# A hybrid SSD and attention encoder layer on eight cores: the last convolution tile takes its blocks in reverse, and own pieces and y's gating move under the last tiles

**Trace summary.** One profiled execution on the slowest core, in us unless ns is written; L12 is line 12 of the kernel. 1 busy time (PEld: TensorE's weight loads), 2 busy tenths in 40 slices (PEclk: granted clock), 3 DMA queues, 4 the chain that ended last, 5 costly groups with the idle time before them and its releaser, 6 DMA issues.

```text
span 602.4 us, 8587 instructions; the slowest of 8 cores (593.4 to 602.4 us)
## 1 busy us (share of the span) xinstructions
PE 569.9 (95%) x2776; PEld 466.9 (77%) x2776; DVE 467.3 (78%) x597; ACT 341.4 (57%) x401; POOL 96.3 (16%) x89
## 2 busy tenths in 40 slices
PE   4989999999898999999999999999969999999995
PEld 2688887888686888888888878887857676888884
DVE  2988999769886666666686786779799987899893
ACT  3655355663734544454454673486579547787771
POOL 2000000753331041400221501041140000000000
PEclk9889999999999999999999999999999989999999
DMA  8953015654204113112136456337499998999970
GB/s 240 314 175 106 1 40 171 73 175 31 75 8 63 36 37 71 35 36 69 33 145 208 115 202 198 116 109 277 118 339 333 345 340 274 335 324 326 344 274 35
DMA packets 22157, 98.56 MB, mean 164 GB/s; under 512 B 2466, under 2 KB 2786, under 8 KB 16354
## 3 DMA queue, kind: packets, MB, share of 16 engines
q1 hardware_dynamic: 19730, 93.79, 46.3%
q10 hardware_dynamic: 2384, 4.23, 5.8%
HBM read 97.45 MB, written 0.56 MB: 163 GB/s over the span
## 4 chain that ended last, share of the span: by engine, by line
PE 72%; DVE 13%; DMA 5%; issue 5%; ACT 3%; DVEq 0%; SPq 0%; ACTq 0%
PE ps L1308 11%; PE ps L1309 10%; PE ps L1310 10%; PE ps L1316 9%; PE ps L1317 8%; PE ps L1319 8%; DMA wraw<-wp 4%; PE ps L1418 3%; DVE cacc L943 2%; DVE llo L1180 2%; PE ps L1565 2%; PE ps L1432 2%; DVE wlo L924 2%; DMA xr<-xt 2%; DVE xr L902 1%
## 5 line engine op out<-in xcount | busy, mean ns | idle before, releaser
L1308 PE MATMUL ps<-h_all,whi 128*128 128x512 f32 (+1 forms) x336 | 134.9, 401 | 1.1 <-DVE craw L953 1.1
L1310 PE MATMUL ps<-h_all,wlo 128*128 128x512 f32 (+1 forms) x336 | 131.4, 391 | 0.0
L1309 PE MATMUL ps<-h_all,whi 128*128 128x512 f32 (+1 forms) x336 | 131.3, 391 | 0.0
L943 DVE SCALAR_TENSOR_TENSOR cacc<-praw,cols_sb,cacc 128x1024 f32<-128x1024 f32 x80 | 107.6, 1345 | 9.8 <-ACT cacc L578 1.5
L1180 DVE TENSOR_TENSOR llo<-lraw,lhi 128x2048 fp32r<-128x2048 f32 x45 | 100.9, 2287 | 8.2 <-ACT lhi L773 8.0
L924 DVE TENSOR_TENSOR wlo<-wraw,whi 128x1024 fp32r<-128x1024 f32 x76 | 97.0, 1312 | 12.6 <-ACT whi L536 12.2
L536 ACT CAST whi<-wraw 128x1024 fp32r<-128x1024 f32 x76 | 78.0, 1047 | 24.9 <-DMA wraw<-wp 23.2
L773 ACT CAST lhi<-lraw 128x2048 fp32r<-128x2048 f32 x45 | 84.1, 1910 | 7.3 <-PE ps L1319 4.7
L1308 PEld LDWEIGHTS ps<-h_all,whi 128*128 128x128 f32 x336 | 64.0, 190 | 15.8 <-issue 3.9
L1310 PEld LDWEIGHTS ps<-h_all,wlo 128*128 128x128 f32 x336 | 63.9, 190 | 13.0
L1309 PEld LDWEIGHTS ps<-h_all,whi 128*128 128x128 f32 x336 | 64.1, 191 | 12.0
(11 more groups left out here) (234 smaller groups left out, 970.5 us busy)
## 6 DMA issues: line engine op xcount, KB each, us to landing
lraw<-wp SPq DMA_DIRECT2D x45, 1024.0 KB, 12.3
wraw<-wp SPq DMA_DIRECT2D x76, 512.0 KB, 5.3
seg<-cum_d ACTq DMA_DIRECT2D x16, 256.0 KB, 5.7
xr<-xt SPq DMA_DIRECT2D x4, 640.0 KB, 14.0
xr<-xt SPq DMA_DIRECT2D x4, 384.0 KB, 6.4
post<-post SPq DMA_DIRECT2D x2, 512.0 KB, 9.2
x_res<-x_own SPq DMA_DIRECT2D x1, 512.0 KB, 13.3
out<-result SPq DMA_DIRECT2D x2, 256.0 KB, 2.1
```

What stands on the lines that cost most here:

```text
L943: ins = ve.scalar_tensor_tensor(dst[:], src[:, :, j:j + CHUNK], w(j), dst[:], ALU.mult, ALU.add)
L1308: te.matmul(dst, wh[:, w], cols_(h_hi, k), start=k == 0, stop=False, skip_group_check=True)
L1309: te.matmul(dst, wh[:, w], cols_(h_lo, k), start=False, stop=False, skip_group_check=True)
L1310: ins = te.matmul(dst, wl[:, w], cols_(h_hi, k), start=False, stop=k == KT - 1, skip_group_check=True)
```

**Timings so far.**

- median of 3 runs: 604.16 us (603.78 to 605.28)
- the profiled execution's own time: 603.99 us
- its span on the slowest core: 602.4 us (the cores: 593.4 to 602.4)
- PE busy: 569.9 us, 95%
- DVE busy: 467.3 us, 78%
- ACT busy: 341.4 us, 57%
- DMA: 98.56 MB, mean 164 GB/s
- chain that ended last: PE 72%, DVE 13%, DMA 5%, issue 5%, ACT 3%

**Task.**

```python
h = rmsnorm(x, pre_mix_norm)
z, xBC, dtf_raw, dtb_raw, q, k, v, gate_a, gate_b = _split_cols(h @ w_in, IN_SIZES)
xBC = silu(depthwise_conv(xBC, conv_w, conv_b))             # 5 taps over the sequence of 1024
xs, Bm, Cm = _split_cols(xBC, (2048, 512, 512))
y = bidirectional_ssd(xs, dt_f, dt_b, A_f, A_b, Bm, Cm) + D_skip[:, None] * xs
y = rmsnorm(y * silu(z), ssd_norm)
y_ssd = y @ w_ssd_proj
y_attn = windowed_gqa(q, k, v, attn_sink) @ w_attn_proj
mix = (sigmoid(gate_a) * y_ssd + sigmoid(gate_b) * y_attn) @ w_out
x = x + rmsnorm(mix, post_mix_norm)
g, u = _split_cols(rmsnorm(x, pre_ffn_norm) @ w_ffn_in, (2816, 2816))
x = x + rmsnorm((silu(g) * u) @ w_ffn_out, post_ffn_norm)
```

**Modification.**

- All 40 own pieces now stand between tiles 13 and 18 (4, 4, 8, 8, 8, 8 of them), so none is left behind tile 19; the order is z, the second gate, attention, the first gate.
- The last tile multiplies block 1 first and block 0 last. h is laid out by blocks, so block 1's half of h comes free in the middle of the last tile; the landing buffers of the late pieces are set out anew (10 in place of 9), and each load waits for its own buffer alone.
- y is gated in three parts; 12 of its 16 transposes, with their high and low parts, move under tiles 18 and 19, two come behind the first piece of the SSD projection and two last. y's high and low parts lie in other buffers.
- ScalarE and VectorE convert late pieces 0 to 3 inside the last tile's step, ahead of that tile's second copy (ScalarE) and of its convolution (VectorE).
- Behind tile 19 the pieces 0 to 3 of the SSD projection run ahead of the last tile's turn, and 4 to 7 between state, y's parts and the last transposes.
- Where h is written, the columns that cross the border of the two blocks take two instructions in place of one.

```diff
@@ -97,8 +97,10 @@
         (MID, END)[_j][5 + 2 * _u] += [("turn_p", _u, _j)]
 MID[13] += [("turn_o",)]
 POST = [[] for _ in range(STEPS)]
-_own = [("zg", _j, _k) for _j in range(4) for _k in range(KT)] + [("attn", _k) for _k in range(KT)]
-for _i, _n in ((13, 4), (14, 4), (15, 8), (16, 4), (17, 4), (18, 8), (19, 8)):
+ZG_ORDER = (0, 1, 3, 2)
+_own = [("zg", _j, _k) for _j in ZG_ORDER[:3] for _k in range(KT)] + [("attn", _k) for _k in range(KT)]
+_own += [("zg", ZG_ORDER[3], _k) for _k in range(KT)]
+for _i, _n in ((13, 4), (14, 4), (15, 8), (16, 8), (17, 8), (18, 8)):
     POST[_i], _own = _own[:_n], _own[_n:]
...
@@ -115,6 +117,19 @@
 LEAD = RING1 - 1
 
 
+def blocks(i):
+
+    return (1, 0) if i == STEPS - 1 else (0, 1)
+
+
+Y_TURNS = ((0, 4, 3, 1), (4, 8, 4, 1), (8, 12, 3, 1), (12, 14, 0, 2), (14, 16, 1, 3))
+
+
+def y_turn_of(t):
+
+    return next(g for g, (a, b, _, _) in enumerate(Y_TURNS) if a <= t < b)
+
...
 NP2 = len(LATE)
-RAW2, RING2 = 9, 5
+RAW2, RING2 = 10, 5
 LEAD2 = RING2 - 1
...
-    wraw = [at(f"wraw{j}", [P, 1024], ring + j * 4 * K) for j in range(RAW1)]
-    ring_hi = ring + RAW1 * 4 * K
-    whi = [at(f"whi{j}", [P, 1024], ring_hi + j * 4 * K, F32R) for j in range(RING1)]
-    wlo = [at(f"wlo{j}", [P, 1024], ring + j * 4 * K, F32R) for j in range(RAW1)]
+    raw_at = [ring + (j - (NP1 - 1) - 1) % RAW1 * 4 * K for j in range(RAW1)]
+    hi_at = [ring + (RAW1 + (j - (NP1 - 1)) % RING1) * 4 * K for j in range(RING1)]
+    wraw = [at(f"wraw{j}", [P, 1024], raw_at[j]) for j in range(RAW1)]
+    whi = [at(f"whi{j}", [P, 1024], hi_at[j], F32R) for j in range(RING1)]
+    wlo = [at(f"wlo{j}", [P, 1024], raw_at[j], F32R) for j in range(RAW1)]
 
     r4 = room(2 * KT * L * 4)
-    h_all = at("h_all", [P, 2, KT, L], r4, F32R)
-    h_hi, h_lo = h_all[:, 0], h_all[:, 1]
...
     lraw = [at(f"lraw{j}", [P, 2048], off) for j, off in enumerate(landing)]
     llo = [at(f"llo{j}", [P, 2048], off, F32R) for j, off in enumerate(landing)]
-    lhi = [at(f"lhi{j}", [P, 2048], off, F32R) for j, off in enumerate(slots[5:8] + slots[11:13])]
-    y_hi = at("y_hi", [P, XT, CHUNK], r3, F32R)
-    y_lo = at("y_lo", [P, XT, CHUNK], r3c, F32R)
+    lhi = [at(f"lhi{j}", [P, 2048], off, F32R) for j, off in enumerate(highs)]
+    y_hi = at("y_hi", [P, XT, CHUNK], r5, F32R)
+    y_lo_at = [r1 + 16 * K + t * 512 for t in range(8)] + [r1 + 24 * K + 512 + t * 512 for t in range(7)] + [r1 + 36 * K]
+    y_lo = [at(f"y_lo{t}", [P, CHUNK], off, F32R) for t, off in enumerate(y_lo_at)]
     y_attn = at("y_attn", [P, D], r2 + 8 * K)
     merged = at("merged", [P, D], r2 + 12 * K)
     junk = at("junk", [P, D], r2 + 16 * K)
...
+
+        return h_all[:, 0, hl, k, OWN * CHUNK:(OWN + 1) * CHUNK]
+
+    def slot_free(eng, off):
+
+        if off == r3:
+            eng.wait_ge(S("conv_done"), STEPS)
+        elif off in in_h[1]:
+            eng.wait_ge(S("blk_done"), STEPS)
+        elif off in in_h[0]:
+            eng.wait_ge(S("piece_done"), NP1)
+        else:
+            over = [n for n in range(NP1 - RAW1, NP1) if off <= raw_at[n % RAW1] < off + 8 * K]
+            over += [n for n in range(NP1 - RING1, NP1) if off <= hi_at[n % RING1] < off + 8 * K]
+            eng.wait_ge(S("piece_done"), max(over) + 1)
+
...
@@ -373,20 +416,17 @@
                 piece(n)
 
 
-            sp.wait_ge(S("piece_done"), PIECE["tile", STEPS - 1] + 1)
-
             def late(m):
-                if m >= RAW2:
+                if m < RAW2:
+                    slot_free(sp, landing[m])
+                else:
                     sp.wait_ge(S("late_done"), m - RAW2 + 1)
-                if m == 5:
-                    sp.wait_ge(S("piece_done"), NP1)
                 sp.dma_start(lraw[m % RAW2][:], wp2_d[m]).then_inc(S(f"l_landed{m % RAW2}"), 16)
             for m in range(NP2):
                 late(m)
                 if m == LPIECE["ffn", 0, 2]:
-                    sp.wait_ge(S("y_squared"), 3)
+                    sp.wait_ge(S("late_done"), LPIECE["out", 0])
                     sp.dma_start(x_res[:], xres_d).then_inc(S("x_res_landed"), 16)
-                    sp.wait_ge(S("late_done"), LPIECE["out", 0])
                     for j in range(2):
                         sp.dma_start(post[j][:], post_d[j:j + 1, :].to_broadcast((P, D))).then_inc(S("post_landed"), 16)
...
+                if first:
+                    act.wait_ge(S("blk_done"), i + 1)
                 else:
                     act.wait_ge(S("piece_done"), PIECE["tile", i] + 1)
-                if b == 0 and i == 1:
+                if first and i == 1:
                     act.wait_ge(S("dt_turned"), 1)
-                if b == 0 and i >= 2:
+                if first and i >= 2:
                     act.wait_ge(S("conv_done"), i - 1)
                 sc.copy(praw[i % 2][:, b * JB:(b + 1) * JB, PAD:PAD + CHUNK], tiles_4(ps[:, b, :])).then_inc(S("tile_in"), 1)
 
...
@@ -750,9 +808,18 @@
                 fill(MID[i])
                 if pair_prep(i) is not None:
                     decay_exp(pair_prep(i))
+                if i == STEPS - 2:
+                    y_high(range(8))
+                if i == STEPS - 1:
+                    late_hi(0)
+                    late_hi(1)
                 if q is not None and q + 1 < PAIRS:
                     seg_load(q + 1)
-                tile_move(i, 1)
+                if i == STEPS - 1:
+                    y_high(range(8, 12))
+                    late_hi(2)
+                    late_hi(3)
+                tile_move(i, blocks(i)[1])
                 middle_tap(i)
                 if i == SUM_DT:
                     seg_load(0)
...
                               ).then_inc(S(f"{name}_root"), 1)
-            for t in range(8):
-                y_high(t)
+            late_hi(4)
+            y_high((12, 13))
+            square_y(0, 0, D)
+            square_y(1, D, (PAIRS - 1) * 256)
             tile_silu(STEPS - 1)
-            late_hi(0)
             decay_exp(PAIRS - 1)
             root_table()
-            late_hi(1)
+            late_hi(5)
             state_move(PAIRS - 1)
-            late_hi(2)
-            late_hi(3)
-            for t in range(8, 12):
-                y_high(t)
-            square_y(0, 0, D)
-            square_y(1, D, (PAIRS - 1) * 256)
-            for m in range(4, 8):
-                late_hi(m)
+            late_hi(6)
+            late_hi(7)
             square_y(2, (PAIRS - 1) * 256, INNER)
-            for t in range(12, 16):
-                y_high(t)
+            y_high((14, 15))
             late_hi(8)
             root(3, "y")
             for m in range(9, XT // 2 + LEAD2):
...
@@ -1042,6 +1091,25 @@
                 dve.wait_ge(S("seg_done"), q + 1)
                 ve.tensor_tensor(seg[:, 0], seg[:, 0], seg[:, 1], ALU.min).then_inc(S("arg_done"), 1)
 
+            def gate_y(c0, c1):
+
+                dve.wait_ge(S("zg_done"), 2)
+                ve.tensor_tensor(y[:, c0:c1], y[:, c0:c1], z_sb[:, c0:c1], ALU.mult).then_inc(S("y_gated"), 1)
+
+            def y_low(ts):
+                for t in ts:
+                    g = y_turn_of(t)
+                    dve.wait_ge(S("y_hi_done"), Y_TURNS[g][1])
+                    ve.scalar_tensor_tensor(y_lo[t][:], ps[:, Y_TURNS[g][2], (t % 4) * P:(t % 4 + 1) * P],
+                                            cols[:, COL_SSD + t:COL_SSD + t + 1], y_hi[:, t, :].bitcast(F32), ALU.mult, ALU.subtract
+                                            ).then_inc(S("y_lo_done"), 1)
+
+            def late_lo(m):
+                if m < NP2:
+                    dve.wait_ge(S("l_hi_done"), m + 1)
+                    ve.tensor_tensor(llo[m % RAW2][:], lraw[m % RAW2][:], lhi[m % RING2][:].bitcast(F32), ALU.subtract
+                                     ).then_inc(S("l_lo_done"), 1)
+
             def y_pair(q):
 
                 dve.wait_ge(S("y_done"), q + 1)
...
@@ -1159,14 +1224,30 @@
                 fill(MID[i])
                 if q is not None:
                     y_pair(q)
+                if i == STEPS - 3:
+                    gate_y(0, (PAIRS - 2) * 256)
+                if i == STEPS - 2:
+                    dve.wait_ge(S("piece_done"), PIECE["attn", KT - 1] + 1)
+                    dve.wait_ge(S("zg_done"), 3)
+                    ve.tensor_tensor(halves(y_attn[:]), ps[:, 6:8, :], halves(gate[:, 1, :]), ALU.mult).then_inc(S("y_attn_done"), 1)
                 if pair_prep(i) is not None:
                     decay_min(pair_prep(i))
+                if i == STEPS - 2:
+                    y_low(range(8))
+                if i == STEPS - 1:
+                    late_lo(0)
+                    late_lo(1)
+                    y_low(range(8, 12))
+                    late_lo(2)
+                    late_lo(3)
                 if i != SUM_DT:
                     turned_out(i - 1)
                 fill(END[i])
                 if i > 1:
-                    for n in soon(i)[:1 if i == STEPS - 1 else None]:
+                    for n in soon(i):
```

(174 more changed lines are left out.)

38 lines of the change are left out of this document (9 added, 29 removed).

**Estimate beforehand.** TensorE was taken to bound the kernel nearly everywhere. Moved work of 11.8 us against a tail of 50 us shrunk by 8 gave 3.8 us slower, shaded to 3: 607.2 us, range 601.0 to 611.5.

**After the run.** New time over old: 1.0225, so slower.

The changed kernel takes 616.8 us (median of 5 runs, 614.86 to 629.31) against 603.78 us before (602.07 to 605.28); the ratio is 1.0225, with a 95% interval of 1.0196 to 1.0253. It is 13 us slower, where 3 were forecast.

A forecast was written before the change was run, and what follows sets the result against it.

The forecast's parts named there:

- the sum: Last tile and tail: 11.8 us of work moved ahead, the 50 us tail shortened by 8, net 3.8 us slower.
- the net loss that the forecast had (3.8): Up to the merge: 3.8 us slower, as the tail shrinks by 8 us but 11.8 were moved ahead; shaded to 3.
- That TensorE bounds the kernel and only the tail holds idle time: TensorE busy nearly everywhere, but 38.38 of 47 us between 437 and 484 us; at most some 8.6 us can be won.
- That VectorE's order decides the tail: Tail: four late subtractions and four low parts of y take 10.1 us; copies start 7.9 us after last tile, merge +42.
- That the last tile comes later by the moved TensorE work and nothing else: Ahead of the tail: eight own pieces (10.9 us) and eight of y's transposes (0.89) start the last tile 11.8 us later.
- That nothing behind the merge can be won by earlier loads: Behind the merge: TensorE has no wait that an earlier transfer could remove.
- The other side: Tail: four late pieces converted earlier, last convolution not delayed, idle 8.6 us shrink to about 4, giving 600 us; faster 0.25.

**Why the prediction was wrong in its size.**

The forecast was 607.2 us, 3 us slower; measured were 616.8 us, 13 us slower and outside the forecast range of 601.0 to 611.5. The direction was right, and two thirds of the loss were not in the sum.

**The main cause.** The change transposes y's first eight tiles under tile 18, into the two PSUM banks that the turn of tile 17 writes a few microseconds later. So that turn must wait until ScalarE has made the eight high parts and VectorE the eight low parts. VectorE had four own pieces' low parts, the product with the attention gate and the decay's min ahead of them, and ScalarE the decay's exp, which waits for that min. VectorE's timeline of the changed kernel:

```profile
406.63 4.63 DVE L973 TENSOR_TENSOR wlo<-wraw,whi 128x1024 fp32r<-128x1024 f32 x4
411.17 1.22 DVE L1232 TENSOR_TENSOR y_attn<-ps,gate 128x1024 f32<-128x1024 f32 x1
412.30 0.68 DVE L1092 TENSOR_TENSOR seg<-seg 128x512 f32<-128x512 f32 x1
416.12 2.16 DVE L1103 SCALAR_TENSOR_TENSOR y_lo<-ps,cols_sb,y_hi 128x128 fp32r<-128x128 f32 x8 [3.13 <-ACT y_hi L729]
```

and ScalarE's:

```profile
413.06 1.28 ACT L643 ACT_TABLE_LOAD   x1 [3.63 <-DVE seg L1092]
414.36 0.63 ACT L643 ACTIVATE seg<-seg 128x512 f32<-128x512 f32 x1
414.89 2.15 ACT L729 ACTIVATE y_hi<-ps,cols_sb 128x128 fp32r<-128x128 f32 x8
```

ScalarE waits 3.63 us for VectorE's min, then VectorE waits 3.13 us for ScalarE's high parts, and TensorE waits 5.30 us for both. Its granted clock behind that is 0.52, the lower of its two levels (1.2 GHz), until 424 us:

```profile
413.00:418.00 5.00, 0.12 (x1) 0.00 (x0) 1.88 (x8) 4.78 (x12) 4.32 (x4) 0.90 0.33 105
418.00:424.00 6.00, 5.58 (x18) 4.79 (x19) 3.07 (x6) 2.84 (x3) 2.95 (x3) 0.52 0.00 0
```

The stretches that hold the wait and the slow clock are 5.8 and 2.1 us longer than their work accounts for, as means over the cores: 7.9 of the 12.3 us that the traces show between the turn of tile 15 and the end. The Trainium skill (TensorE: Matmul & The Clock Gate, section "What's actually happening") has a clock gate that lets pulses through by how busy the engine has recently been; the trace agrees, with 1.00 before the wait and 0.52 behind it.

**That it is this wait** is shown by two kernels. With y's transposes in two other banks and no order changed, the wait was gone and turn 16 to turn 17 fell from 29.3 to 23.8 us, as long as its work. With the high and low parts of y first in the two queues it fell to 24.0. In both the time fell by only 4 to 5 us (medians of 612.7 and 611.9 us), because the crossed waits stayed: ScalarE still stood 3.6 us ahead of the exp. In the first of them VectorE waited 3.1 us for y's high parts and came late to the own pieces, and TensorE waited 2.6 us for a low part; in the second VectorE waited 3.5 us for an own piece's high part, and TensorE 1.7 us for low parts. With the 0.68 us min moved ahead of y's low parts too, the kernel took 609.1 us. Three small moves in two queues, with the same work, gave back half of the loss: the ratio to the kernel before, measured beside it each time, fell from 1.0225 to 1.0113, and what the traces show between the turn of tile 15 and the end from 12.3 to 6.9 us.

**What the rest is.** Turn 18 waits 2.8 us in the same manner for y's parts 8 to 11, which stand behind two late pieces; the tail from there to the merge is 1.0 us longer than before's tail less the work that left it, so none of its idle time was won. Together these 3.9 us are the net loss that the forecast had (3.8): 12.2 us of work moved ahead of the last tile's end, against a tail that is 8.3 us shorter from there to the merge, as means over the cores. The other orders that were tried only moved these waits. With y's parts 8 to 11 put first and late subtraction 3 behind the last convolution, turn 18 no longer waited, but the fourth SSD piece then waited 6.9 us and the kernel took 614.0 to 616.1 us. With late pieces 5 to 8 converted sooner in the tail the 3.8 us wait for a late piece became two waits of 3.0 and 1.7 us for y's last pair, and the tail stayed at 41.4 us. Of the 6.9 us that are left with the three moves made, these two terms make 4.0, and 1.8 more stand between turns 16 and 17 (25.3 us against 23.5 us of work), where turn 17 still waits up to 1.0 us for y's low parts and most cores some 0.4 us for a piece's. The other 1.1 us lie in the rest of the span; none of this was taken apart further.

**The prediction step by step.**

- That TensorE bounds the kernel and only the tail holds idle time: right for the kernel before. In the changed kernel tile 18's step holds 5.3 us of idle time too.
- That VectorE's order decides the tail, with four late subtractions ahead of the last convolution: right, and its sum too. The copies began 7.0 us behind the last tile's matmuls, where 7.9 were forecast, and from the end of these matmuls (449.4 us) to the merge (491.1 us) the tail took 41.8 us; 42 were forecast.
- That the last tile comes later by the moved TensorE work and nothing else, 11.8 us: this step failed. Turn 15 to the end of the last tile's matmuls grew by some 20 us, 12.2 of work (y's third group of four transposes was also left out of the sum) and about 8 of the wait and the slow clock, which the sum had at nothing. The wait on y's low parts stands ahead of the turn in the diff, and an estimate of it could have been added up from before's trace: the banks' readers end when VectorE's queue gets to them.
- That nothing behind the merge can be won by earlier loads: right. Late pieces were first issued 63.6 us ahead of the merge in place of 47, and the stretch behind it took 120.3 us against 120.0.
- The other side, 600 us if the late pieces' subtractions fit in early: they didn't; the first began at 446.5 us, 2.9 us ahead of the end of the last tile's matmuls, behind y's seventh pair, whose matmuls ended at 443.4 us.

The Trainium skill (PSUM — Partial Sum Buffer, section "PSUM bank collisions raise a hardware error") asks for a semaphore by bank and quadrant, not by address. Here the turn overwrites the very columns of the two banks that ScalarE and VectorE read, so its wait is due by address too; with y's transposes in two other banks the 5.3 us were gone. What happens without the wait no run here shows.

**What to carry to other kernels.**

Filling a PSUM bank early frees nothing: who reads it, on which queue, and what stands ahead of the readers sets when its next user may start, so count a wait in the diff like any instruction, from the queues of the engines that release it. Where two engines with queues in order feed each other in both directions in one step (here a min for an exp, and high parts for low parts), try the short releasing instruction first in its queue: 0.68 us of VectorE in another place shortened one stretch by 2.4 us, and lengthened the one ahead of it by 1.2. Work moved under a stage in which TensorE is never idle came out at least as long as it is; the gain must be found in the stretch that it leaves, and here VectorE's chain kept that stretch from getting shorter.

**What was unexpected of the hardware.**

TensorE's clock fell behind a wait of 2.8 us on some cores and not on others. In the changed kernel all eight cores idled 2.76 to 2.78 us ahead of tile 18's turn. The slowest core went on at 1.00:

```profile
452.00:458.00 6.00, 5.86 (x31) 5.00 (x32) 6.00 (x7) 5.85 (x8) 3.66 (x1) 1.00 0.92 293
```

Three more did so too. The other four had a granted clock of 0.50 to 0.73 over the 5 us behind the wait, in the same execution, and came to tile 19's turn after 14.1 to 15.6 us in place of 13.4. Behind the longer wait ahead of tile 17's turn, of 5.0 to 5.3 us, the clock fell on all eight (0.50 to 0.70 over 5 us). With the own pieces a step earlier the slowest core idled 2.77 us at tile 18's turn and went on at 0.50 (its eight transposes took 1.94 us):

```profile
450.00:456.00 6.00, 5.59 (x18) 4.76 (x19) 6.00 (x7) 4.58 (x4) 2.50 (x1) 0.50 0.66 209
```

So a wait of 2.8 us cost nothing more on some cores, and 0.6 to 2.1 us more up to the next turn on others; what decided it was not tried.
